# In a mixer's ticks, a part of a weight unit is placed ahead of the turning of a head's probabilities

**Trace summary.** The page is one execution under the profiler, slowest core; times in us unless marked ns, Lnnn a source line. Parts: engine busy times, 40 slices in busy tenths (PEclk is TensorE's granted clock), DMA queues, the critical chain, the costliest instruction groups (busy, mean ns, idle before and its releaser), DMA issues.

```text
span 1075.8 us, 16103 instructions
## 1 busy us (share of the span) xinstructions
PE 1065.0 (99%) x6102; PEld 915.4 (85%) x6102; DVE 792.8 (74%) x1384; ACT 669.7 (62%) x1186; POOL 119.1 (11%) x212
## 2 busy tenths in 40 slices
PE   9999999999999999999999999999999999999997
PEld 7998788888888997888888888888878978888885
DVE  7767677787877776787767788987885778566575
ACT  7678677565666776766556765454476767445443
POOL 1033110010100531020000000111000210000000
PEclk9999999999999999999999999999999999999999
DMA  9932359888865633687877568878745445565551
GB/s 360 326 127 86 111 176 341 290 300 301 305 217 170 229 127 111 214 322 264 282 244 272 181 213 296 294 265 319 275 164 187 139 155 181 193 196 195 182 191 59
DMA packets 65533, 238.33 MB, mean 222 GB/s; under 512 B 7429, under 2 KB 8613, under 8 KB 64688
## 3 DMA queue, kind: packets, MB, share of 16 engines
q1 hardware_dynamic: 51696, 188.82, 51.8%
q0 software_dynamic: 13040, 47.85, 11.9%
q10 hardware_dynamic: 720, 0.62, 0.2%
HBM read 236.15 MB, written 1.11 MB: 221 GB/s over the span
## 4 chain that ended last, share of the span: by engine, by line
PE 93%; DVE 4%; ACT 1%; issue 1%; DMA 0%; POOL 0%; DVEq 0%; ACTq 0%
PE bank L1693 23%; PE bank L1662 15%; PE bank L1663 15%; PE bank L1664 15%; PE bank L1697 12%; PE bank L1830 2%; PE bank L1899 1%; PE bank L1881 1%; PE bank L1720 1%; PE bank L1715 1%; PE bank L1723 1%; PE bank L1768 1%; PE bank L1873 1%; PE bank L1872 1%; DVE w_lo L1141 1%
## 5 line engine op out<-in xcount | busy, mean ns | idle before, releaser
L1141 DVE TENSOR_TENSOR w_lo<-raw,w_hi 128x1024 fp32r<-128x1024 f32 x348 | 414.2, 1229 | 68.3 <-ACT w_hi L737 65.8
L737 ACT ACTIVATE w_hi<-raw 128x1024 fp32r<-128x1024 f32 x345 | 348.8, 1052 | 64.4 <-DMA raw<-in_stream 64.1
L1693 PE MATMUL bank<-a_two,w_hi 128*128 128x512 f32 x1088 | 271.9, 392 | 0.0
L1693 PEld LDWEIGHTS bank<-a_two,w_hi 128*128 128x128 f32 x1088 | 198.4, 188 | 37.4
L946 ACT ACTIVATE cross<-bank 128x256 f32<-128x256 f32 x136 | 51.4, 381 | 190.7 <-PE bank L1697 190.5
L1662 PE MATMUL bank<-w_lo,hid_hi 128*128 128x512 f32 x432 | 169.2, 392 | 0.2
L1663 PE MATMUL bank<-w_hi,hid_lo 128*128 128x512 f32 x432 | 168.7, 390 | 0.0
L1664 PE MATMUL bank<-w_hi,hid_hi 128*128 128x512 f32 x432 | 168.1, 389 | 0.0
L1697 PEld LDWEIGHTS bank<-a_two,w_lo 128*128 128x128 f32 x1088 | 148.4, 190 | 10.6
L1697 PE MATMUL bank<-a_two,w_lo 128*128 128x256 f32 x1088 | 151.7, 282 | 0.0
L1385 DVE TENSOR_TENSOR hid_act<-bank,cross 128x256 f32<-128x256 f32 x96 | 39.6, 422 | 86.7 <-ACT cross L946 86.5
(11 more groups left out here) (234 smaller groups left out, 1339.9 us busy)
## 6 DMA issues: line engine op xcount, KB each, us to landing
raw<-in_stream SPq DMA_DIRECT2D x348, 512.0 KB, 5.0
ada_raw<-in_ada POOLq DMA_DIRECT2D x72, 512.0 KB, 5.3
cmpw<-in_stream SPq DMA_DIRECT2D x4, 1024.0 KB, 9.6
rel_band<-rel_scratch POOLq DMA_DIRECT2D x2, 1024.0 KB, 11.2
cum_row<-cum_scratch POOLq DMA_DIRECT2D x4, 512.0 KB, 5.7
gate_row<-gate_scratch POOLq DMA_DIRECT2D x3, 512.0 KB, 6.3
h<-in_x SPq DMA_DIRECT2D x2, 512.0 KB, 4.4
silu_row<-in_c_row POOLq DMA_DIRECT2D x2, 512.0 KB, 6.4
```

The lines of the kernel that those rows point to most:

```text
L737: nc.scalar.activation(w_hi[:, u % RING, part_], raw[:, u % RING, part_], ACT.Copy).then_inc(hi_ready, 1)
L1141: nc.vector.tensor_tensor(w_lo[:, u % RING, part_], raw[:, u % RING, part_], w_hi[:, u % RING, part_].bitcast(F32), ALU.subtract).then_inc ...
L1693: nc.tensor.matmul(ps[bank][:, 0:2 * T], wh[:, k, cols_], a_two[:, :, k, :], start=k == 0, stop=False)
```

**Starting point.**

- median of three runs: 1077.61 us
- the profiled execution: 1077.94 us
- its span: 1075.8 us
- TensorE matmul busy: 1065.0 us (99%), 6102 instructions
- VectorE busy: 792.8 us (74%)
- ScalarE busy: 669.7 us (62%)
- TensorE's share of the chain that ended last: 93%
- granted TensorE clock, mean: 0.999

**Task.**

```python
s = (jnp.einsum('bhqd,bhkd->bhqk', qc, k).astype(jnp.float32) * scale
     + cq[..., None] - cum[:, :, None, :])
p = masked_softmax(s, key_pos[None, :] <= t[:, None])
return jnp.einsum('bhqk,bhkd->bhqd', p, v).astype(jnp.float32)
```

**Modification.** In a tick that has scores and no products of values, the extra products and the part of the weight unit are issued between the scores and the turning. In all other ticks they stay last. The programs of the other engines are not touched.

```diff
                 for tick in ticks:
                     for i in tick.s:
                         scores(kind, i, first)
+                    if tick.s and not tick.pv:
+                        extras(tick)
+                        unit(tick)
                     for j in tick.t:
                         turn_probs(j)
                     for i in tick.pv:
                         products(kind, i)
-                    extras(tick)
-                    unit(tick)
+                    if not tick.s or tick.pv:
+                        extras(tick)
+                        unit(tick)
```

**Effect.** Slower: a run takes 1.3% more time than it did.

The changed kernel takes 1091.09 us (median of four runs, 1090.91 to 1092.36) against 1077.54 us for the kernel before beside it. The ratio is 1.0126 with a 95% interval of 1.0114 to 1.0139: slower by 13.5 us. The span of the profiled execution is 1088.8 us against 1075.8 us.

A forecast was written before the change was run, and what follows sets the result against it. The prediction took TensorE, busy 99% of the span, as the bound. Score waits of 7 us, less 1.5 us for extra products, plus 0.5 us at each of two back-to-back turnings, made about +6 us: 1083.6 us, between 1080.0 and 1088.5.

The forecast's parts named there:

- the main mechanism: At moved turnings: turnings now end their tick, and the in-order engines serving TensorE would cause new waits, about +6 us in sum.
- TensorE can't gain: Around the turnings: the change could gain only TensorE's idle time there, and the trace shows hardly any.
- the score waits: Quarter-unit ticks: scores wait for late logits, 0.3 us at each of 24 moved turnings, 7 us.
- 1.5 us that extra products give back: Some even ticks: extra products give slack back, say 1.5 us off the waits.
- The sum of copy, w_lo, reciprocal and logits: VectorE after an odd head's turning, first mixer's quarter-unit tick: these four take 2.6 us against a tick of 2.2 us.
- two turnings back to back, 0.5 us each: Two ticks of the later mixers: another turning from the same bank follows at once and waits a whole copy, 0.5 us each.
- In half-unit ticks nothing is lost: Ticks holding a half weight unit: moving the turning there was claimed to cost nothing.
- The other side: Behind scores: VectorE and ScalarE catch up, hidden waits shrink 0.1 us a turning, time near 1075 us; chance of faster 0.07.

**Why the prediction was wrong.**

The time is outside the range that was given (1080.0 to 1088.5 us, most likely 1083.6 us) and the measured growth, 13.5 us, is more than twice the 6 us forecast. The direction and the main mechanism held; terms of the sum were missing or too small.

**The main cause.** Moving the turning behind the unit part does not touch TensorE's own work but hands the turned probabilities to VectorE and ScalarE up to 1.5 us later (a quarter unit) or 2.9 us later (a half unit). These engines work in program order: they idle, then do the copy and all that stands behind it, and TensorE, 99% busy before, waits for the single score bank and the single bank of turned probabilities. TensorE's waits in the three mixers grew from 1.4 to 15.3 us, 8.1 us of them before scores. With TensorE's program left as changed and only the order of VectorE's and ScalarE's work around the late copy altered tick by tick, the waits before scores fell to 2.2 us and the time from 1091.1 to 1084.4 us. That shows half of the loss to be the order of work behind a late copy.

**Right: TensorE can't gain.** The prediction said that there was next to nothing to win since TensorE is 99% busy. From one head's scores to the next, no stretch of the three mixers got shorter by more than 0.15 us.

**Wrong step: the score waits, 0.3 us for each of 24 turnings moved in quarter-unit ticks (7 us), less 1.5 us that extra products give back.** That is 5.5 us. Ticks of a quarter unit end in 7.7 us of score waits, 6.7 us of them by the path that was predicted: a late turning in one tick, its copy, and the logits that the scores behind the next tick need. What it costs hangs on that next tick, and so the average near 0.3 us is luck:

| The moved turning is followed by | turnings | scores that waited |
|---|---|---|
| a quarter unit alone | 10 | 7, by 5.6 us |
| a quarter unit and extra products | 5 | 1, by 1.2 us |
| products of values | 7 | none |
| another turning at once | 2 | none |

So the plain tick costs 0.56 us and not 0.3 us. The sum of copy, w_lo, reciprocal and logits had left out VectorE's small work: the three longest waits (1.4, 1.2 and 1.2 us) stand where VectorE has, ahead of the logits, 0.9 us or 1.35 us of arithmetic of the compressed attention, or two splits of finished tiles, 0.74 us. The slack that was counted on did come. Behind two of the five ticks with extra products the logits ended 1.72 and 1.24 us before the next scores, where 0.15 us is the least in this trace, and their extra products lasted 1.86 and 1.54 us: without them these scores would have waited 0.3 and 0.5 us. In the tick that did wait the products took 0.55 us. Some 1.3 us, as an estimate from these rows, against the 1.5 us predicted.

**Wrong step: the sum had no term for the turnings that have not moved.** Seven of the nine in ticks with products of values that follow a moved one, with only the scores between the two, wait for its copy: 3.2 us against 0.6 us before, when three turnings waited. Of the steps left out this is the largest. With the turning moved in the half-unit ticks alone the kernel took 1080.65 us against 1077.74 us, and three such waits of about 0.55 us are its largest part.

**Too small: two turnings back to back, 0.5 us each.** It is 1.0 us each. From the start of the first to that of the second there are the turning (0.49 us), 0.04 us to VectorE's copy, the copy (0.56 us) and 0.15 us to the second turning, 1.24 us in all, where TensorE without a wait would go on 0.25 us after the first one's start; the prediction counted the copy alone. With VectorE and ScalarE reordered so that work thought ready came ahead of the late copies, putting these two turnings back in their place took 1.8 us off the span of the profiled execution (1087.5 to 1085.7 us).

**Wrong step: "In half-unit ticks nothing is lost".** One wait of scores of 0.38 us lies there, and two of the seven turnings that have not moved follow a half-unit tick. And at the start of the second and third mixers' output projection a unit part or a head's scores wait for the split of the last stacked queries, which VectorE does in part behind a late copy: unit parts 1.2 and 0.9 us, scores 1.0 us (this is what the 7.7 us of score waits have over the 6.7 us). The kernel before waited 0.7 us there, and the prediction had no term for it.

The sum as it should have been: scores 8.1, turnings that have not moved 3.2 - 0.6, unit parts 2.1 - 0.7, turnings back to back 2.0 us, less 0.5 us that the kernel before waited elsewhere: 13.6 us, against 13.5 us measured. The prediction summed up to 6.5 us.

**The other side.** Its strongest way, that the engines behind TensorE catch up during the unit part and the time ends near 1075 us, did not come: they used much of the unit part not to catch up but to idle. VectorE stood 22.1 us in 19 waits for a turning and ScalarE 30.6 us in 15, against 3.3 us in 4 and 8.7 us in 9 before, while VectorE's waits for scores fell only from 22.6 to 11.2 us.

What stays open: of the score waits 2.2 us are left in the order chosen tick by tick and were not taken apart by a run of their own, and the waits of turnings ahead of products of values and for the stacked queries were read from traces, not removed by themselves.

**What to carry to other kernels.**

When an instruction of the bounding engine is moved later, write down for each in-order engine that consumes its result what stands behind the consuming instruction and which of it the bounding engine needs next; the move costs that whole chain less its slack, small operations included, and also delays the next user of the same buffer. Look too at the instructions that have not moved: with one buffer, each border between moved and unmoved ones can be a collision, as seven of nine were here. And look at what the next stretch of work holds, as the same late turning cost 1.4 us, or nothing where more products followed. Reorder the consumers tick by tick: the same order that saves 1.2 us in one tick costs 1.4 us in another, if what was taken for ready work is not ready.

**What the runs showed that was not expected.**

Putting VectorE's copy last was the worst change of all, by the order of two engines together: 1107.2 us with ScalarE's copy ahead of its exponentials, 1094.5 us with it behind them. A reordering of one engine should be judged with the other's order in view.

Long waits can cost more than themselves. In the 1107.2 us kernel TensorE's granted clock went from 1.00 to 0.50 (the lower of its two levels, 1.2 GHz) in three stretches of 3 us and more, behind waits of 2.9, 2.9 and 3.2 us, and each made the way to the next scores 1.6 us longer; behind another wait of 2.9 us it stayed at 1.00. The changed kernel has no TensorE wait over 1.5 us in its mixers, and there its clock was 1.00 throughout.

The change of operand type between turnings (float32) and unit parts costs nearly the same wherever it stands: a tick of 3.63 us became 3.66 us. With the turning last, the first of the unit's matmuls comes 0.42 us behind the scores and the next scores 0.25 us behind the turning; before, the turning came 0.42 us behind the scores and the unit's first matmul 0.27 us behind the turning.
